# More weight buffers in the first layer of a two-layer decoder trunk, with the engines' orders planned anew

### Which function is being tuned?

```python
# layer 0: _gated_deltanet, chunks of tokens, 8 heads
qkv, z, beta_logit, a_logit = jnp.split(x @ w_in, [GDN_CONV, GDN_CONV + GDN_V, GDN_CONV + GDN_V + H], axis=-1)
qkv = _causal_conv_silu(qkv, conv_w)
...
def step(state, xs):
    qk_n, q_n, u_n, w_n, kd_n, gl_n = xs
    v_new = u_n - jnp.einsum("bhcd,bhde->bhce", w_n, state)
    o = jnp.einsum("bhcd,bhde->bhce", q_n, state) + jnp.einsum("bhij,bhje->bhie", qk_n, v_new)
    state = state * jnp.exp(gl_n)[..., None, None] + jnp.einsum("bhcd,bhce->bhde", kd_n, v_new)
    return state, o
...
o = _rmsnorm(_unchunk(o), norm_g).reshape(bsz, t_len, GDN_V)
o = o * jax.nn.silu(z.astype(f32))
return o.astype(x.dtype) @ w_out
# layer 1: _swa_sinks; after each layer:
x = _layernorm(DEEPNORM_ALPHA * x + y, ln_g[i], ln_b[i])
```

### Which lines change?

The DMA scratch is set to 1 KB. There are three raw buffers in place of two and four places of split weights in place of three during the q, k and v projections. From slice 24 on there are six places in place of five. The number of raw buffers from slice 42 on stays at four, so one of them is now placed late instead of two. The first four slices are still fetched by hand, and the slices whose low part GpSimd makes stay the same. `plan()` runs with the new numbers and gives new orders.

```diff
-RAW, LATE_RAW, RING, LATE_RING = 2, 4, 3, 5
+RAW, LATE_RAW, RING, LATE_RING = 3, 4, 4, 6
+BY_HAND = 4
...
-    return Q1_AT + 4 <= n < Q1_AT + 6 or Z1_AT <= n < OUT_AT[1] + LATE_RING
+    return Q1_AT + 4 <= n < Q1_AT + 6 or Z1_AT <= n < OUT_AT[1] + 5
...
-        if n >= 2 * RAW:
+        if n >= BY_HAND:
             add("act", "fetch", ("fetch", n, 0), 0.06, ("dve", "low", n - RAW, 1))
         for i in range(2):
-            add("act", "high", ("high", n, i), 0.57 if n else 0.0, *((n >= 2 * RAW and ("act", "fetch", n, 0), free) if i == 0 else ()))
+            add("act", "high", ("high", n, i), 0.57 if n else 0.0, *((n >= BY_HAND and ("act", "fetch", n, 0), free) if i == 0 else ()))
...
-    nc = _bacc.Bacc("TRN2", target_bir_lowering=False, num_devices=CORES)
+    nc = _bacc.Bacc("TRN2", target_bir_lowering=False, num_devices=CORES, dynamic_dma_scratch_size=1024)
```

### Where does the old version spend its time?

One profiled execution on the slowest core, in us unless ns is written; L12 is line 12 of the kernel. 1 busy time (PEld: TensorE's weight loads), 2 busy tenths in 40 slices (PEclk: granted clock), 3 DMA queues, 4 the chain that ended last, 5 costly groups with the idle time before them and its releaser, 6 DMA issues.

```text
span 522.7 us, 11063 instructions; the slowest of 8 cores (503.5 to 522.7 us)
## 1 busy us (share of the span) xinstructions
PE 465.9 (89%) x4161; PEld 383.9 (73%) x4161; DVE 384.9 (74%) x767; ACT 262.0 (50%) x710; POOL 172.0 (33%) x324
## 2 busy tenths in 40 slices
PE   1899999799998897999999999789998896869983
PEld 0577888588887786888888789568777674757962
DVE  1767888678875786668878888886666658996864
ACT  2666755354663462365475475454352343747740
POOL 4001057360710650640550570460300002495710
PEclk9999999999999799699999999959897997998978
DMA  7813356726326307127517316735432844755311
GB/s 210 251 46 124 94 159 147 180 60 151 92 56 161 79 12 200 39 57 179 107 28 214 93 46 153 175 89 151 120 122 51 317 126 170 235 168 158 125 40 40
DMA packets 60837, 65.70 MB, mean 126 GB/s; under 512 B 38704, under 2 KB 45424, under 8 KB 60784
## 3 DMA queue, kind: packets, MB, share of 16 engines
q1 hardware_dynamic: 45904, 30.85, 22.9%
q10 hardware_dynamic: 14880, 34.15, 22.2%
HBM read 56.95 MB, written 6.98 MB: 122 GB/s over the span
## 4 chain that ended last, share of the span: by engine, by line
PE 67%; DVE 17%; DMA 8%; ACT 4%; issue 2%; ACTq 2%; DVEq 0%; POOL 0%; SPq 0%
PE ps L822 30%; PE ps L837 5%; DMA v_turn<-v_tok 4%; DVE w_lo L560 3%; DVE conv L1429 3%; PE ps L974 3%; PE ps L960 3%; PE ps L988 3%; PE ps L883 3%; PE ps L1164 3%; DMA k_dec<-in_xt 2%; PE ps L1012 2%; ACTq L537 2%; PE ps L806 2%; PE ps L1058 2%
## 5 line engine op out<-in xcount | busy, mean ns | idle before, releaser
L822 PE MATMUL ps<-act_hi,w_hi 128*128 128x512 f32 (+1 forms) x320 | 125.0, 391 | 0.0
L822 PE MATMUL ps<-act_lo,w_hi 128*128 128x512 f32 (+1 forms) x320 | 124.5, 389 | 0.0
L822 PE MATMUL ps<-act_hi,w_lo 128*128 128x512 f32 (+1 forms) x320 | 123.9, 387 | 0.0
L1429 DVE SCALAR_TENSOR_TENSOR conv<-xs,convw,conv 128x512 f32<-128x512 f32 (+1 forms) x120 | 91.5, 763 | 6.2 <-ACT xs L1210 4.5
L551 ACT ACTIVATE w_hi<-w_raw 128x512 fp32r<-128x512 f32 x132 | 76.2, 625 | 31.4 <-PE ps L837 11.4
L560 DVE TENSOR_TENSOR w_lo<-w_raw,w_hi 128x512 fp32r<-128x512 f32 x102 | 67.8, 699 | 14.7 <-ACT w_hi L551 14.5
L822 PEld LDWEIGHTS ps<-act_hi,w_hi 128*128 128x128 f32 x320 | 61.8, 193 | 8.6 <-issue 0.3
L822 PEld LDWEIGHTS ps<-act_hi,w_lo 128*128 128x128 f32 x320 | 61.6, 193 | 8.4
L822 PEld LDWEIGHTS ps<-act_lo,w_hi 128*128 128x128 f32 x320 | 61.8, 193 | 7.8
L757 POOL TENSOR_TENSOR v_tok<-v_tok,sc_rk 128x1024 f32<-128x1024 f32 x8 | 16.7, 2086 | 133.3 <-DMA v_tok<-v_turn 133.3
L777 POOL TENSOR_TENSOR rank<-inverse,blocks 128x24 f32<-128x24 f32 (+10 forms) x120 | 40.7, 339 | 50.9 <-DMA blocks<-blocks_in 32.5
(11 more groups left out here) (240 smaller groups left out, 942.6 us busy)
## 6 DMA issues: line engine op xcount, KB each, us to landing
w_raw<-in_w_tiles ACTq DMA_DIRECT2D x24, 512.0 KB, 4.3
w_raw<-in_wb SPq DMA_DIRECT2D x16, 512.0 KB, 4.6
blocks<-blocks_in SPq DMA_DIRECT2D x32, 128.0 KB, 3.8
v_turn<-v_tok ACTq DMA_DIRECT2D x8, 512.0 KB, 4.6
v_tok<-v_turn ACTq DMA_DIRECT2D x32, 128.0 KB, 3.9
w_raw<-in_wa ACTq DMA_DIRECT2D x8, 512.0 KB, 3.9
w_raw<-in_a_w_out ACTq DMA_DIRECT2D x8, 512.0 KB, 3.9
w_raw<-in_b_w_out SPq DMA_DIRECT2D x8, 512.0 KB, 3.9
```

Source lines behind the costliest of these rows:

```text
L822: mm = pe.matmul(ps[:, g % 2, 0:WIDTH[g]], lhs[:, k * P:(k + 1) * P], rhs[:, k, cols], start=(i == 0), stop=(i == GROUP - 1))
L1429: ins = dve.scalar_tensor_tensor(conv[b][:, :], xs[b][:, first:first + wide], convw[:, k, tile:tile + 1], conv[b][:, :], ALU.mult, ALU.add)
```

### How fast was the old version?

| what | value |
|---|---|
| time, median of 3 runs | 520.78 us (517.12 to 552.0) |
| span of the profiled execution, slowest core (core 3) | 522.7 us |
| spans of all cores in it | 503.5 to 522.7 us |
| PE, DVE, ACT, POOL busy | 465.9, 384.9, 262.0, 172.0 us |
| chain that ended last | PE 67%, DVE 17%, DMA 8% |
| DMA moved | 65.70 MB, mean 126 GB/s |
| mean granted TensorE clock, die 0 and die 1 | 0.945, 0.951 |

### What did the forecast say?

First layer bound by TensorE's queue where projection matmuls fill scan gaps, by VectorE from 335 to 352 us. 520.8 - 2 - 5 = 513.8 us; small waits on splits elsewhere bring it to 513, range 504 to 521.

### Did it help?

Slower: a run takes 2.1% more time than it did.

The changed kernel takes 530.55 us (median of 4 runs, 526.61 to 533.85), the kernel before 518.95 us (median of 4 runs). The ratio is 1.0208 with a 95% interval of 1.0152 to 1.0264: slower by 2.1%, about 11 us; the interval does not settle whether it is more than 2%.

What follows compares the result with a forecast made beforehand.

Steps and rivals of the forecast that it cites:

- the new order moves other steps: All engines' orders: planning with the new buffer numbers shifts other steps, counted as plus or minus 4 us, nothing in the sum.
- The stall at the last slice of the output projection: Output projection: the last a_w_out slice is in its raw buffer before the first output matmul; 3 to 7 us back, counted 5.
- The stretch from 335 to 352 us: First layer, where projection filling has run out and VectorE sets the pace: a fourth place moves some splits ahead, 2 us gained.
- The way to the other side: VectorE and ScalarE: splits ahead of scan steps lose 0.7 us at some 15 places, giving 524 us; slower by over 2%, 0.08.
- slice 42 can be fetched only after the split of slice 41: Weight fetches: slice 42 shares slice 41's raw buffer, so its fetch waits for that split; counted as nothing.

### Why was the prediction wrong?

Predicted were 513 us, in a range from 504 to 521; measured were 530.55 us. The main cause: the planner, run again with the new numbers of buffers, made later orders for all engines, and every engine follows its order whatever is ready. With the new buffers and scratch but the old orders the kernel took 515.97 us against 519.29 for the kernel before (ratio 0.9919); with the new orders in the same buffers its ratio is 1.0208. So the new orders cost 1.0208 / 0.9919 = 1.029, about 15 us, and the buffers give back 0.8%, about 4 us. Between these two kernels the mean span of the cores in the traces grows from 507.0 to 520.4 us: for the same 4161 matmuls TensorE is busy 463.4 us in place of 455.9, and idle 57.0 us in place of 51.1.

- **That the new order moves other steps, "for which I count plus or minus 4 us", and so nothing in the sum: this step failed.** It was the largest term of all, about +15 us. It need not have been guessed, since the planner's own ends for the first layer go from 387.5 to 397.5 us, and these can be read before anything runs. A list scheduler that is told of more room takes whatever is ready first, and a plan that was early with one set of numbers is not early with another. Its ends for other numbers (390.4 for a third raw buffer alone, 396.2 for six late places alone, 397.5 for all three) are all later than the 387.5 of the old numbers, although each set allows the old order. With the planner's own costs and all three new numbers, the old order still ends at 387.5 us.
- **Where the delay is plainest.** Against the kernel with the same buffers and the old orders, the triangular solve ends 5.9 us later at head 0 already, and 17.2 us later at head 2. VectorE's last copy of head 2's solve waits 11.4 us behind other work, where it waited 1.4. The planner takes the step that can start soonest and breaks ties by a fixed rank; on a busy engine all that is ready ties, and the solve steps have the last rank. Planning that one copy first, with all else planned anew, did not help (ratio 1.0252), and orders with head 2 on time but heads 6 and 7 late were slow too (1.0144). So that copy is neither needed for the loss nor enough to explain it, and the time went with the end of the whole plan. By the Trainium skill, page "PSUM — Partial Sum Buffer", section "Engine vs sequencer instructions", the queues of ScalarE, VectorE and GpSimd are "strict FIFO"; the trace agrees, in that the copy's input was there at 191.7 us and it ran at 203.1 us, after everything that stood before it; VectorE even idled for 0.87 us before one of these steps while the copy was ready.
- **The stall at the last slice of the output projection, 3 to 7 us, counted as 5: the mechanism was right, the sum too high.** TensorE itself stood still there for 2.2 us on core 3, the slowest, and 6.4 us on core 1. The wait of VectorE for that slice was 2.1 to 7.4 us before and is at most 0.2 us in the changed kernel. What all the buffers give with the old orders is 0.8%, about 4 us, where this and the next term together were counted as 7; with the old orders the fetch keeps its old place in ScalarE's order, and 0.4 to 4.1 us of the stall stay on seven cores. With the new orders TensorE's waits for ScalarE's `v_new` in the scans, 2.3 to 8.2 us before, grew to 7.9 to 12.5 us. They are one place where the lateness shows and not its cause: with the old buffers and one step of VectorE planned late, the kernel was as slow (ratio 1.0243) and these waits were 2.8 to 5.7 us.
- **The stretch from 335 to 352 us, counted as 2 us: no gain.** VectorE is busy 15.1 of 17 us there in the changed kernel and was 14.7. The time from the last q, k, v matmul to the first gate matmul, mean of the cores, was 19.2 us (325.9 to 345.1) and is 22.7 us in the changed kernel; with the old orders in the new buffers it is 18.9 us (321.6 to 340.5). A split that the order places there is made there, however many places are free.
- **The way to the other side was named, but too small, and its picture was off.** It spoke of splits put ahead of scan steps, 0.7 us at each of 15 places, and 524 us. In the 11.4 us in which the copy of head 2 waited on core 0, splits take 1.3 us; most of the rest is convolution, a transpose, scalars, decayed keys and matrices of other heads. The chance of slower by over 2% was put at 0.08.
- **That slice 42 can be fetched only after the split of slice 41, whose raw buffer it now shares,** was counted as nothing, and no run shows a cost of it: the kernel with the new buffers and the old orders has this wait and is 0.8% faster.
- **The scratch.** The run with all the buffers and the old orders had the 1 KB scratch too and was 0.8% faster, so it costs nothing that shows. It was not tried alone. By the Trainium skill, page "SBUF — State Buffer", section "SBUF size: 192, 224, or 256?", the descriptor scratch takes 16 KiB of each partition; no run here shows that figure. The three added buffers of 128 x 1024 floats (one raw, one high, one low) need 12 KB of each partition.

What stays open is which of the planner's choices behind head 2 cost how much, and why the chip loses more than the plan says: about 15 us for 10.0 planned, and 12.6 us (2.43% of 519.29) for 8.6 planned in the run with the old buffers and one step of VectorE planned late.

### What carries over to other kernels?

Where orders are planned ahead, a change of buffers is two changes: the room and the order. Test them apart by freezing the old order, which more room always allows as long as nothing new is waited for, and keep the better plan; compare the planner's own ends before anything runs. Do not repair the one step that looks worst in the trace without looking at the planned end again: the time here went with the end of the plan, in five sets of orders in the same buffers, and not with that step.

### What was not expected of the hardware?

The planner knows nothing of TensorE's clock, yet its later orders also ran at a lower one. By the rows of the dies, the mean granted clock was 0.952 and 0.954 with the old orders in the new buffers and 0.940 and 0.937 in the changed kernel. The records have two levels, 1.00 and 0.50 (2.4 and 1.2 GHz), so the share of time at the lower one is 2 x (1 - clock): 9.4% of 508 us, or 48 us, against 12.3% of 519 us, or 64 us. Sixteen more microseconds at half speed can cost at most 8 us, and TensorE was busy 7.5 us longer for the same matmuls (463.4 us against 455.9, mean of the cores). So the clock may be what lies between the 10 us planned and the 15 measured. Whether it caused the delay or followed from TensorE's gaps was not tested.
